# Conditioning row, low parts of one weight unit, next inputs and warm-up products of a decoder layer, reordered

## What was changed

ScalarE copies the first conditioning row ahead of rounding the first half of unit 0. The low parts of unit 14 are made in pieces of one output tile over all four chunks, no longer of one chunk over all tiles; each piece is announced by itself, TensorE goes on by pieces and takes its banks in pairs, and `take_ada` comes after the last piece. In unit 6 `take_half(1)` stands ahead of the block, and `lo_half_u(1)` one pair earlier. The next inputs are made (`make_u(1)`) between the second and third tile of unit 14, and split behind its fourth; both stood one and more units later. Of 24 warm-up turns of the identity 8 remain, followed by four products of 512 columns and four of 400 on the rounded first half of unit 0.

```diff
--- before.py
+++ after.py
@@ -618,10 +618,10 @@
                 return w[:, 0, :].rearrange("p (c n) -> p c n", c=2)[:, :, h * UC:(h + 1) * UC]
 
             copy_x(range(KC))
+            copy_row(0, 0)
             act.wait_ge(half_landed, 16)
             act.wait_ge(part_done, split_slot_free(0))
             nc.scalar.activation(half_of(w_hi, 0), half_of(raw, 0), ACT.Copy).then_inc(half_hi, 1)
-            copy_row(0, 0)
             half_u(0)
             act.wait_ge(raw_landed[0], landed(0))
             nc.scalar.activation(half_of(w_hi, 1), half_of(raw, 1), ACT.Copy).then_inc(hi_ready, 1)
@@ -871,11 +871,10 @@
                     lo, r, hi = (w.rearrange("p (c n) -> p c n", c=2)[:, :, cols]
                                  for w in (w_lo[:, n % HL, :], raw[:, n % RAW, :], w_hi[:, n % HL, :]))
                 else:
-                    cols = slice(p * UC, (p + 1) * UC)
-                    lo, r, hi = w_lo[:, n % HL, cols], raw[:, n % RAW, cols], w_hi[:, n % HL, cols]
-                r = tt(lo, r, hi.bitcast(F32), ALU.subtract)
-                if n < 2 * HU:
-                    r.then_inc(lo_pieces, 1)
+                    cols = slice(p * P, (p + 1) * P)
+                    lo, r, hi = (w.rearrange("p (c n) -> p c n", c=KC)[:, :, cols]
+                                 for w in (w_lo[:, n % HL, :], raw[:, n % RAW, :], w_hi[:, n % HL, :]))
+                tt(lo, r, hi.bitcast(F32), ALU.subtract).then_inc(lo_pieces, 1)
                 if p == PAIRS - 1:
                     dve.drain().then_inc(unit_split, 1)
 
@@ -907,6 +906,8 @@
 
             def half_block(n):
 
+                if n == HU - 1:
+                    take_half(1)
                 for p in range(PAIRS):
                     t = n % HU * 8 + 2 * p
                     dst = PB[:, t:t + 2, :] if t < 32 else G[:, t - 32:t - 30, :]
@@ -920,9 +921,7 @@
                         lo_piece(n, PAIRS - 1)
                     else:
                         lo_piece(n + 1, p - 1)
-                    if n == HU - 1 and p == 0:
-                        take_half(1)
-                    if n == HU - 1 and p == 2:
+                    if n == HU - 1 and p == 1:
                         lo_half_u(1)
 
             def conv_step(at):
@@ -960,35 +959,43 @@
                     tt(H[:, XC:XC + PT, :], y, U[:, CONV_HI:CONV_HI + PT, :].bitcast(F32),
                        ALU.subtract).then_inc(yc_ready, 1)
 
-            def in_block(q, i, steady=True, first=0):
-
-                for j in range(first, 4):
-                    last = q == 3 and i == 3 and j == 3 if isinstance(q, int) else False
+            def in_block(q, i, steady=True):
+
+                for j in range(4):
+                    last = not steady and i == 3 and j == 3
                     lo_part((j + 1) % RAW, q * 16 + 4 * i + j + 1, GW if last else US)
                     for m in range(MT):
                         t = 16 * i + 4 * j + m
                         dst = PB[:, t, :] if t < 32 else G[:, t - 32, :]
                         dve.wait_ge(part_done, done(q * 16 + 4 * i + j, m))
-                        if first:
-                            cp(dst, bank[m][:, 0:TOK]).then_inc(psum_free, 1)
-                        else:
-                            tt(dst, bank[m][:, 0:TOK], dst, ALU.add).then_inc(psum_free, 1)
-                    if (steady and i == 2 and j == 1) or (first and j == 2):
+                        tt(dst, bank[m][:, 0:TOK], dst, ALU.add).then_inc(psum_free, 1)
+                    if steady and i == 2 and j == 1:
                         make_u(q + 1)
-                    if (steady and i == 2 and j == 2) or (first and j == 3):
+                    if steady and i == 2 and j == 2:
                         split_u(q + 1)
-                    if not steady and not first:
+                    if not steady:
                         if 4 * i + j >= 11:
                             dve.drain().then_inc(gates_ready, 1)
                         conv_step(4 * i + j)
 
             for n in range(2 * HU):
                 half_block(n)
-                if n == 2 * HU - 1:
-                    take_ada(2, SH1 + 4, SC1 + 4)
             lo_piece(2 * HU, PAIRS - 1)
+            take_ada(2, SH1 + 4, SC1 + 4)
             dve.wait_ge(x_ready, NT)
-            in_block(0, 3, steady=False, first=2)
+
+            def first_tiles(n, tiles):
+                for m in tiles:
+                    dve.wait_ge(part_done, done(n, m))
+                    cp(G[:, 4 * n + m - 32, :], bank[m][:, 0:TOK]).then_inc(psum_free, 1)
+
+            lo_part(3, 15)
+            first_tiles(14, (0, 1))
+            make_u(1)
+            first_tiles(14, (2, 3))
+            split_u(1)
+            lo_part(0, 16)
+            first_tiles(15, range(MT))
             with dve.Fori(1, 3) as q:
                 for i in range(4):
                     in_block(q, i)
@@ -1397,6 +1404,13 @@
                 for k in range(count):
                     nc.tensor.transpose(bank[3][:, 0:P], ident, ident)
 
+            def wide_warm(widths):
+
+                pe.wait_ge(half_hi, 1)
+                for w in widths:
+                    for k in range(4):
+                        mm(bank[3][:, 0:w], w_hi[:, 0, k * P:(k + 1) * P], w_hi[:, 0, 0:w], start=True, stop=True)
+
             turn_x(range(KC))
             first_unit(0, 0)
             pe.wait_ge(vec_landed, len(VECTORS) * 16)
@@ -1414,7 +1428,8 @@
             first_unit(0, 3)
             warm(5)
             ada_turn(0)
-            warm(24)
+            warm(8)
+            wide_warm((512, 400))
             for n in range(2 * HU):
                 if n == 3:
                     first_unit(1, 0)
@@ -1436,9 +1451,15 @@
                     pe.wait_ge(hist_ready, 1)
                 if HU <= n < HU + 6:
                     turn_x((2 * n - 10, 2 * n - 9))
-            pe.wait_ge(psum_free, pair_free(PAIRS * 2 * HU + 1))
-            for n in range(2 * HU, N_IN):
-                unit(n, n, 4 * n, (U, 0), (U, KC))
+            n = 2 * HU
+            for m in range(MT):
+                pe.wait_ge(lo_pieces, PAIRS * n + m + 1)
+                if m % 2 == 0:
+                    pe.wait_ge(psum_free, pair_free(PAIRS * n + m // 2))
+                for c in range(KC):
+                    r = three(bank[m][:, 0:TOK], w_of(n % HL, c, m), U[:, c, :], U[:, KC + c, :], c == 0, c == KC - 1)
+                r.then_inc(part_done, 1)
+            unit(n + 1, n + 1, 4 * (n + 1), (U, 0), (U, KC))
 
             def in_unit(q, i, j):
                 unit(j, q * 16 + i * 4 + j, q * 64 + i * 16 + 4 * j, (U, q * 8), (U, q * 8 + KC))
```

## The program it belongs to

```python
ada = (c @ w_ada + b_ada)[:, None, :]
sh1, sc1, g1, sh2, sc2, g2 = jnp.split(ada, N_ADA, axis=-1)
u = x * (1 + sc1) + sh1
proj = u @ w_in                      # 2048 x 8192
z_p, x_c, b_c, c_c, gate_p, gate_c = jnp.split(proj, [o1, o2, o3, o4, o5], axis=-1)
...                                  # pooling and convolution branches, their up projections, w_o
x = _layernorm(ALPHA * x + g1 * mixed, ln1_g, ln1_b)
u2 = x * (1 + sc2) + sh2
h = jnp.square(jax.nn.relu(u2 @ w_ff1 + b_ff1))
x = _layernorm(ALPHA * x + g2 * (h @ w_ff2 + b_ff2), ln2_g, ln2_b)
```

## The kernel as it stood

| | us |
|---|---|
| device time, median of 3 (1496.35 to 1497.48) | 1496.96 |
| the profiled execution's own time | 1495.95 |
| its span | 1493.8 |
| PE busy in the span | 1456.8 (98%) |
| PEld, DVE, ACT busy | 1372.1 (92%), 867.0 (58%), 529.2 (35%) |
| first product of unit 0 starts | 30.48 |
| first product of unit 14 starts | 132.72 |
| first product of unit 16 starts | 147.66 |
| PE busy from 26 to 28, 28 to 30, 30 to 32 (granted clock 1.00 in each) | 1.50, 2.00, 1.76 |
| PE busy from 22 to 24, 24 to 26 (granted clock 1.00 in each) | 1.83, 0.18 |

### One profiled run, no edit

The page is one execution under the profiler, slowest core; times in us unless marked ns, Lnnn a source line. Parts: engine busy times, 40 slices in busy tenths (PEclk is TensorE's granted clock), DMA queues, the critical chain, the costliest instruction groups (busy, mean ns, idle before and its releaser), DMA issues.

```text
span 1493.8 us, 28194 instructions
## 1 busy us (share of the span) xinstructions
PE 1456.8 (98%) x11889; PEld 1372.1 (92%) x11889; DVE 867.0 (58%) x1032; ACT 529.2 (35%) x368; POOL 67.6 (5%) x67
## 2 busy tenths in 40 slices
PE   6999999999999999999899999999999999999996
PEld 5888988888889799898799999999999999999995
DVE  2777566566688655548755454554545545455467
ACT  2332232233325323234544333443334433344333
POOL 0000000000360000000040000000000000000000
PEclk9999999999999999999999999999999999999998
DMA  9986888888884986785855555555555554555531
GB/s 321 339 295 218 317 290 291 320 299 290 310 313 151 368 319 242 273 323 185 309 184 169 189 176 180 186 170 191 174 180 185 171 193 169 184 183 173 193 112 59
DMA packets 173762, 343.32 MB, mean 230 GB/s; under 512 B 5900, under 2 KB 15516, under 8 KB 173677
## 3 DMA queue, kind: packets, MB, share of 16 engines
q1 hardware_dynamic: 172930, 341.14, 65.9%
q0 software_dynamic: 368, 1.18, 0.3%
q10 hardware_dynamic: 404, 0.14, 0.0%
HBM read 340.15 MB, written 2.79 MB: 230 GB/s over the span
## 4 chain that ended last, share of the span: by engine, by line
PE 87%; issue 8%; DVE 3%; SPq 1%; DMA 1%; ACT 0%; DVEq 0%; POOL 0%; ACTq 0%; POOLq 0%
PE main L1274 27%; PE main L1275 27%; PE main L1276 27%; PE ps_ada L1305 5%; SPq L331 1%; DMA raw<-in_w_in 1%; PE ps_adat L1369 1%; DVE w_lo L800 0%; DVE PB L935 0%; DVE G L1148 0%; DVE U L1180 0%; DVE G L1142 0%; DVE G L916 0%; DVEq L1147 0%; DVE G L1137 0%
## 5 line engine op out<-in xcount | busy, mean ns | idle before, releaser
L800 DVE TENSOR_TENSOR w_lo<-raw,w_hi 128x2048 fp32r<-128x2048 f32 (+1 forms) x213 | 488.1, 2292 | 470.2 <-ACT w_hi L572 469.3
L572 ACT ACTIVATE w_hi<-raw 128x2048 fp32r<-128x2048 f32 (+1 forms) x227 | 429.8, 1893 | 897.4 <-PE main L1276 897.4
L1274 PE MATMUL main<-U,w_hi 128*128 128x264 f32 (+1 forms) x2320 | 662.9, 286 | 9.7 <-issue 3.0
L1276 PE MATMUL main<-U,w_lo 128*128 128x264 f32 (+1 forms) x2320 | 659.6, 284 | 0.0
L1275 PE MATMUL main<-U,w_hi 128*128 128x264 f32 (+1 forms) x2192 | 621.0, 283 | 0.0
L1274 PEld LDWEIGHTS main<-U,w_hi 128*128 128x128 f32 x2320 | 436.8, 188 | 43.9 <-issue 33.8
L1276 PEld LDWEIGHTS main<-U,w_lo 128*128 128x128 f32 x2320 | 436.3, 188 | 0.0
L1275 PEld LDWEIGHTS main<-U,w_hi 128*128 128x128 f32 x2192 | 412.9, 188 | 0.0
L1274 PE MATMUL main<-H,w_hi 128*128 128x264 f32 x1280 | 365.1, 285 | 0.0
L1276 PE MATMUL main<-H,w_lo 128*128 128x264 f32 x1280 | 362.4, 283 | 0.0
L1275 PE MATMUL main<-H,w_hi 128*128 128x264 f32 x1152 | 327.4, 284 | 0.0
(11 more groups left out here) (190 smaller groups left out, 537.0 us busy)
## 6 DMA issues: line engine op xcount, KB each, us to landing
raw<-in_w_ff SPq DMA_DIRECT2D x128, 1024.0 KB, 5.2
ada_raw<-in_w_ada SPq DMA_DIRECT2D x80, 1024.0 KB, 7.0
raw<-in_w_in SPq DMA_DIRECT2D x63, 1024.0 KB, 9.4
raw<-in_w_o SPq DMA_DIRECT2D x16, 1024.0 KB, 8.6
raw<-in_w_pool_up SPq DMA_DIRECT2D x8, 1024.0 KB, 9.7
raw<-in_w_conv_up SPq DMA_DIRECT2D x8, 1024.0 KB, 10.7
PB<-in_w_ada SPq DMA_DIRECT2D x7, 1024.0 KB, 12.8
PB<-in_w_ada SPq DMA_DIRECT2D x8, 512.0 KB, 9.3
```

What stands on the lines that cost most here:

```text
L572: nc.scalar.activation(w_hi[:, s % HL, 0:size], raw[:, s, 0:size], ACT.Copy).then_inc(hi_ready, 1)
L800: tt(w_lo[:, s % HL, 0:size], raw[:, s, 0:size], w_hi[:, s % HL, 0:size].bitcast(F32), ALU.subtract).then_inc(unit_split, 1)
L1274: mm(out, wh, x_hi, start=start, stop=False)
L1276: return mm(out, wl, x_hi, start=False, stop=stop)
```

## On the chip

New time over old: 0.9964, so close to no change.

The kernel took 1491.81 us after the change (median of 6 runs, 1489.6 to 1492.13) against 1496.74 us before (median of 6, 1496.24 to 1497.48). The ratio is 0.9964, with a 95% interval of 0.9951 to 0.9976: faster by 0.36%, between 0.24% and 0.49%. The medians lie 4.9 us apart, the ratio makes 5.4 us of 1496.74. The profiled execution took 1492.13 us, with a span of 1489.9 us against 1493.8.

A forecast was written before the change was run, and what follows sets the result against it. TensorE, busy for 98% of the span, was taken to bound the kernel, so only its idle time could be won: 0.2 + 0.7 + 2.2 + 1.2 = 4.3 us, giving 1492.7 us, between 1491.5 and 1494.8.

The forecast's parts named there:

- the step from unit 6 to 7: TensorE's wait for the second two input tiles' low part goes when their conditioning is taken ahead: 0.7 us won.
- the stop before unit 14: TensorE stands 2.28 us for the last of four pieces; by output tile the first is enough: 2.2 us won.
- the start: Before unit 0, VectorE waited only 0.23 us for the conditioning row, so an earlier copy brings 0.2 us.
- Unit 16: TensorE's 1.2 us wait for unit 16's split inputs goes, since they are now split during unit 15.
- The warm-up products: Before unit 0: bring nothing, since the clock already stands at its upper level and they end before the first inputs.
- The way to the other side: Idle behind shortened warm-up lowers the clock; first products at half speed, 10 us lost, about 1502.7 us; slower 0.06.
- the three middle terms: Gains forecast at the step from unit 6 to 7, before unit 14 and before unit 16: 0.7, 2.2 and 1.2 us.

The follow-up runs named there:

- the part at units 14 to 16 alone: Kernel before with unit 14's low parts by output tile, later `take_ada`, next inputs made and split sooner: 1492.6 us, ratio 0.9972.
- everything but the start: Kernel after with the row copied behind the rounding again, 24 identity turns and no wide products: 1490.6 us, ratio 0.9959.
- the pieces alone: Kernel before with unit 14's low parts by output tile and conditioning taken after the last; next inputs not moved: 1492.41 us, ratio 0.9974.
- the start alone: Kernel before with the conditioning row copied ahead of the rounding, 8 turns and eight wide products for 24 turns: 1498.2 us, ratio 1.0006.
- the step from unit 6 to 7 alone: Kernel before with the second two input tiles' conditioning ahead of unit 6 and their low part one pair earlier: 1496.19 us, ratio 0.9996.

## Looking back

### Why the prediction came out as it did

The forecast was 4.3 us, to 1492.7 us; 1491.81 us was measured, 4.9 us by the medians and 5.4 us by the ratio (0.9964, interval 0.9951 to 0.9976). The direction held, and so did the mechanism between unit 6 and unit 16. Three steps of the forecast failed: the stop of TensorE at the step from unit 6 to 7 was priced too low (0.7 us, measured 1.17), the stop before unit 14 was priced too low and its cost in clock at nothing (2.2 us, measured 2.44 to 2.5 and, in some executions, a lower clock behind it), and the start, set down as a gain of 0.2 us, was a loss where the conditioning row is late. Units are the blocks of weights, numbered in the order of their products.

**The main cause.** The kernel became faster because TensorE no longer waits for VectorE at three places between unit 6 and unit 16: from the first product of unit 0 to the first of unit 16 it needed 117.18 us before and 112.15 after, 5.03 us less. The largest share is unit 14, whose low parts come by output tile, so that the first of four pieces is enough to begin. With the part at units 14 to 16 alone the kernel took 1492.6 us against 1496.5 (ratio 0.9972, interval 0.9961 to 0.9983); with everything but the start, 1490.6 us (ratio 0.9959, interval 0.9946 to 0.9973), no less than the whole change gained.

**The step from unit 6 to 7, forecast 0.7 us won by taking the second two input tiles' conditioning sooner: mis-sized, 1.17 us.** The forecast took the wait as the profile lists it. The distance from product to product was 0.94 us in place of 0.12, so the stop cost 0.82. And VectorE, which did the same conditioning work ahead of emptying a pair of banks inside unit 6, emptied them late: a second stop, of 0.29 us, that the list of waits doesn't have. With this step alone changed, the stretch from unit 0 to 7 fell by the same 1.17 us; the kernel's time (ratio 0.9996, interval 0.9987 to 1.0005) doesn't resolve that.

**Unit 14, forecast 2.2 us won by making its low parts by output tile: 2.5 us, and a cost in clock that was left out.** From the last product of unit 13 to the first of unit 14 it took 2.56 us and now takes 0.12. With the pieces alone the same stretch fell by 2.46 us, and nothing of it came back at unit 16, whose wait stayed at 1.2 us. The forecast that later pieces keep ahead of the products held. The forecast took from one profile that the products behind this stop run at full clock. In one kernel that kept the stop, the granted clock fell to 0.50 behind it, and its stretch from unit 14 to 16 took 16.33 us in place of 14.94.

The mean granted clock on record with each timed execution points the same way. It averages 0.99368 over 59 executions of the kernels that keep this stop (the kernel before, the start alone, the step from unit 6 to 7 alone) and 0.99455 over 33 of those without it, and each kernel with the stop lies below each without (0.9935 to 0.9938 against 0.9940 to 0.9949). The difference of 0.0009, of 1494 us, is by estimate 1.3 us: at 0.50 products started 0.22 us apart, at 1.00 0.12, so a stretch at 0.50 loses about half its length. That is about what the traces lack: with the pieces alone the times won 3.9 us by the ratio (0.9974, interval 0.9963 to 0.9984) and the traced stretch 2.46; with the whole change the times won 5.4 us and the two spans lie 3.9 apart. The profiled pair understates the change also in this: its clocks are 0.995 before and 0.993 after, the lowest of the six there. In which stretch the timed executions lost it was not traced, so it is likely, and not shown, that the stop before unit 14 caused all of it.

**Unit 16, forecast 1.2 us won by splitting its inputs sooner: 1.3 us.** Its first product now starts 1.85 us after the conditioning products in front of it, not 3.15. The two banks of unit 14 that are emptied later, behind the making of the inputs, cost nothing, as forecast.

**The start, forecast 0.2 us won by copying the conditioning row first: wrong.** The step took for granted, without saying so, that the row is ready before the first weight half lands, as in the profiled execution before. TensorE makes that row, and its clock in that stretch differs between executions: 1.00 from 20 to 26 us before the change, 0.50 after it, with the same products in the same order, and the row's last eight products took 1.07 us before and 1.94 after; kernels that kept the old start showed 0.50 there as well (from 22 to 24 us in three of them). Where the row is late, ScalarE now comes to the rounding only behind it (the row's copy at 26.12 us, the rounding at 26.60), and VectorE's first low pieces, which stand ahead of taking the row, wait for the rounding. Unit 0 began 5.7 us after the row's copy in all three kernels with the row first (5.72, 5.73, 5.73) and 4.6 us after it in all five with the rounding first (4.59 to 4.63): 1.1 us lost with a late row. Where the row is early, the 0.2 us is borne out in its size: with the row first, unit 0 began 5.24 us after the rounding had begun, before the change 5.56, so at most 0.3 us was won. Late was the more frequent case: in five of the eight profiled executions ScalarE got the row from TensorE only at 25.46 us or later. With the start alone changed, the kernel became no faster (1498.2 against 1496.5 us, ratio 1.0006, interval 0.9997 to 1.0015). Two kernels that differ in the row's place alone took 1490.6 us with the rounding first and 1492.35 with the row first.

**The warm-up products, forecast to bring nothing: held, for another reason.** The forecast said that the clock already stands at its upper level at that place. In the profiled execution after the change it stood at 0.50 until shortly before, and was back at 0.97 from 26 to 28 us, ahead of the wide products at 28.50. With 24 turns of the identity in place of eight and the wide products, the whole change took 1492.35 us (ratio 0.9970, interval 0.9959 to 0.9982). The way to the other side, a clock that falls in the idle time behind the shortened warm-up, showed in no trace: that idle time was 1.45 us where some 2.5 had been reckoned, and from 28 to 34 us the clock was 1.00. The 10 us at half speed that this rival was priced with are in no trace either: the longest stretch at 0.50 around the start lasted 6.8 us (19.3 to 26.1).

So the three middle terms came to 5.03 us where 4.1 had been summed, and the start, set down as a gain of 0.2, took back 1.36 us in the profiled pair, of which 1.1 us is by the order of row and rounding. That the forecast sum of 4.3 us lies near the 3.9 us between the two spans is luck: errors of opposite sign nearly cancelled.

### What to carry to other kernels

Price a stop of TensorE by the distance from its last product to the next one less the running distance, not by the wait that is listed, and look in the units just before it for smaller stops without a listed wait. Before moving a task up on an engine that works in order, ask what it waits for in the worst execution, not in the profiled one: a task that waits for a later event holds back all that stands behind it. Announcing the pieces of a subtraction by the output that needs them lets the product begin with the first piece. Compare the granted clock over several executions before taking it from one profile that a stop costs none.

### What the runs showed of the hardware

Only two levels of TensorE's clock were seen, 1.2 and 2.4 GHz (granted 0.50 and 1.00; a value between, as 0.82 from 18 to 20 us, is a stretch with both: cut finer, it changes from 1.00 to 0.50 at 19.3). At the upper level, products of 264 columns started 0.12 us apart, at the lower one 0.22. With the same order of work on TensorE up to there, six of the eight profiled executions showed the lower level somewhere between 18 and 26 us and two did not, and 2.28 us of idle time was followed by it in one kernel (0.50 from 132 to 134 us) and not in two others with the same idle time.

The Trainium skill, "TensorE: Matmul & The Clock Gate", section "What's actually happening", says of the clock that "the default state is throttled, and activity releases the throttle", and knows two states; the traces agree with the two states, with 0.50 and 1.00. The kernel after departs from that sentence at 19.3 us, where the clock fell in a stretch (18 to 20 us) that the profile lists as busy throughout. The Trainium skill, on the same page in the section "Back-to-back issue gap", gives the columns divided by 1.2 as the nanoseconds between products at the lower level, by estimate 220 for 264 columns; the 0.22 us in the trace agrees.
